# Reordered loads, LayerNorm and residuals in a decoder layer on eight cores, a new layout of the convolution taps, and constant matmuls ahead of the first tokens

### Which function is being tuned?

```python
def hybrid_layer(x, conv_prev, pool_prev, pos0, ...):
    x = x + 0.5 * swiglu(rmsnorm(x, g1), w1g, w1u, w1d)
    h = rmsnorm(x, gm)
    z = h @ w_in + b_in
    u = z[..., :C_CONV] * jax.nn.sigmoid(z[..., C_CONV:2 * C_CONV])
    p_in = z[..., 2 * C_CONV:]
    u_ext = jnp.concatenate([conv_prev.astype(u.dtype), u], axis=1)
    c = depthwise_causal_conv(u_ext, w_dw, b_dw)
    c = jax.nn.silu(layernorm(c, ln_g, ln_b))
    p_ext = jnp.concatenate([pool_prev.astype(p_in.dtype), p_in], axis=1)
    q = multiscale_pool(p_ext, pos0, w_pool, pool_scale)
    x = x + jnp.concatenate([c, q], axis=-1) @ w_out + b_out
    x = x + 0.5 * swiglu(rmsnorm(x, g2), w2g, w2u, w2d)
    return x, u_ext[:, -CONV_HIST:], p_ext[:, -POOL_HIST:]
```

### Which lines change?

The statistics of LayerNorm for group 1, and all its steps on ScalarE and VectorE, are placed one block earlier, and its last tile is finished inside the down phase rather than in the output projection. In the output projection both residuals of a block come ahead of the normalisation of the block before, and the final norm of block 7 is moved behind the two residuals of block 8. The taps of the convolution lie in SBUF by channel group instead of by tap, and VectorE does 10 instead of 6 of group 1's tap steps ahead of the output projection. The load of token block 4 (and so of those behind it) waits for block 2, the second weight for block 4 instead of block 5, and ScalarE's order of squares and copies for blocks 4 to 7 is another. TensorE multiplies a constant matrix of 128x128 72 times before the first transposes, and 6 times after each of the first four blocks.

```diff
-LN_AT = (4, 3)
+LN_AT = (4, 2)
...
+            def warm(count):
+
+                for _ in range(count):
+                    e.matmul(psu[1][:, 0:128], lhsT=ones_ln[:, :], rhs=ones_ln[:, :], start=True, stop=True)
+
+            e.wait_ge(v_const.s, v_const.at(1))
+            warm(72)
             e.wait_ge(v_const.s, v_const.total())
             for b in range(4):
                 transpose(("n1", b))
+                warm(6)
...
             def ln_second(i):
 
-                if i == 2:
+                if i == 1:
                     ln_copies(1, 0)
-                elif i == 3:
+                elif i == 2:
                     ln_mean(1, 0)
                     ln_copies(1, 1)
                     ln_std(1, 0)
-                elif i == 4:
+                elif i == 3:
                     ln_mean(1, 1)
                     ln_copies(1, 2)
+                    ln_std(1, 1)
+                elif i == 4:
+                    ln_out(1, 0)
                 elif i == 5:
-                    ln_std(1, 1)
-                    ln_out(1, 0)
                     ln_mean(1, 2)
-                elif i == 6:
                     ln_std(1, 2)
                     ln_out(1, 1)
+                elif i == 7:
+                    ln_out(1, 2)
...
             deviation(("n1", 4))
-            for b in range(5, 8):
-                deviation(("n1", b))
-                if b < 7:
-                    evacuate(("n1", b - 1))
+            deviation(("n1", 5))
+            deviation(("n1", 6))
+            evacuate(("n1", 4))
+            deviation(("n1", 7))
+            evacuate(("n1", 5))
...
-                if i == 1:
-                    ln_out(1, 2)
...
-                    ins = e.scalar_tensor_tensor(out=acc, in0=ubuf[:, c, k:k + Np], scalar=cc(C_WDW + k * 4 + c), in1=acc, op0=ALU.mult, op1=ALU.add)
+                    ins = e.scalar_tensor_tensor(out=acc, in0=ubuf[:, c, k:k + Np], scalar=cc(C_WDW + c * CONV_W + k), in1=acc, op0=ALU.mult, op1=ALU.add)
...
-                taps = consts[:, C_WDW:C_WDW + 4 * CONV_W].rearrange("p (k c) -> p c k", c=4)[:, c, :]
+                taps = consts[:, C_WDW + c * CONV_W:C_WDW + (c + 1) * CONV_W]
...
             def beside_second(n):
 
-                if n < 6:
-                    conv(3 - n % 2 if n < 5 else len(pending["conv"]))
+                if n < 4:
+                    conv(3 - n % 2 if n < 3 else len(pending["conv"]))
+                elif n == 6:
+                    ln_var(1, 0)
+                elif n == 7:
+                    ln_inverse(1, 0)
                 elif n == 8:
-                    ln_var(1, 0)
+                    ln_scale(1, 0)
...
-                    if i == 1 and f == 1:
+                    if i == 1 and f == 1 and (G, b) != (0, BLOCKS[0][-1]):
                         finish(v)
 
             def out_phase(G):
                 for i, b in enumerate(BLOCKS[G]):
                     v = ("out", b)
                     residual(v, 0, ("o", b, 0), 1.0)
+                    residual(v, 1, ("o", b, 1), 1.0)
                     if i:
                         normalise(("out", b - 1))
-                    residual(v, 1, ("o", b, 1), 1.0)
-                    if G == 1 and i == 0:
-                        ln_scale(1, 2)
-                    elif G == 1 and i == 1:
-                        ln_shift(1, 2)
+                    elif G == 1:
+                        finish(("d2", b - 1))
                 normalise(v)
...
             pending["conv"] = [x for x in conv_order if x[0] == 1]
-            conv(6)
+            conv(10)
...
             cast_load()
-            e.wait_ge(*x_landed(("n1", 5)))
+            e.wait_ge(*x_landed(("n1", 4)))
             cast_load()
...
+                if v == ("n1", 4):
+
+                    e.wait_ge(*x_landed(("n1", 2)))
```

More of the change, by code:

```diff
@@ L1065, in beside_second @@
             def beside_second(n):
-                if n < 6:
-                    conv(3 - n % 2 if n < 5 else len(pending["conv"]))
+                if n < 4:
[4 more added lines that the diff above has]
+                    ln_inverse(1, 0)
                 elif n == 8:
-                    ln_var(1, 0)
+                    ln_scale(1, 0)
                 elif n == 9:
[L1072 to L1075, removed]
                     ln_var(1, 1)
                     ln_shift(1, 0)
+                elif n == 10:
+                    ln_inverse(1, 1)
+                elif n == 11:
+                    ln_scale(1, 1)
                 elif n == 12:
[L1079 to L1082, removed]
                     ln_var(1, 2)
                     ln_shift(1, 1)
+                elif n == 13:
+                    ln_inverse(1, 2)
+                elif n == 14:
+                    ln_scale(1, 2)
                 elif n == 15:
-                    ln_inverse(1, 2)
+                    ln_shift(1, 2)
             def down_phase(f, G):
@@ L1317, in _consts_array @@
     wdw = np.asarray(inp["w_dw"][0], np.float32)
-    for k in range(CONV_W):
-        put(C_WDW + k * 4, wdw[k])
+    for i in range(4):
+        c[:, C_WDW + i * CONV_W:C_WDW + (i + 1) * CONV_W] = wdw[:, i * 128:(i + 1) * 128].T
     return c
```

### What does the profiler show before the change?

How to read it: one execution, slowest core, us unless ns; L and a number is a source line. 1 busy time by engine, 2 the same in 40 slices (tenths; PEclk the granted TensorE clock), 3 DMA queues, 4 the chain that set the end, 5 groups by cost and what they waited for, 6 DMA issues and landing times.

```text
span 1213.4 us, 18673 instructions; the slowest of 8 cores (1211.2 to 1213.4 us)
## 1 busy us (share of the span) xinstructions
PE 1167.9 (96%) x6364; PEld 607.9 (50%) x6364; DVE 643.8 (53%) x787; ACT 400.3 (33%) x685; POOL 98.7 (8%) x178
## 2 busy tenths in 40 slices
PE   4999999999999999999998999999997999999997
PEld 2444444454466666445663444444443566666443
DVE  3233322221398899867296788888566422222232
ACT  5368412234413211252744412211346511111111
POOL 2000000010111110001000111111000100000000
PEclk9899999999999999999999999999999999999999
DMA  8999843379666664325955999766348974444331
GB/s 211 191 212 204 184 71 87 107 148 190 112 104 105 105 107 71 103 93 119 200 98 168 214 151 138 113 115 119 122 106 228 238 145 70 70 70 70 88 91 47
DMA packets 44649, 157.30 MB, mean 130 GB/s; under 512 B 5760, under 2 KB 6912, under 8 KB 44528
## 3 DMA queue, kind: packets, MB, share of 16 engines
q0 software_dynamic: 25136, 90.68, 46.8%
q1 hardware_dynamic: 13200, 43.71, 11.9%
q10 hardware_dynamic: 6224, 21.71, 4.5%
HBM read 211.60 MB, written 36.37 MB: 204 GB/s over the span
## 4 chain that ended last, share of the span: by engine, by line
PE 89%; ACT 4%; issue 3%; DVE 2%; DMA 2%; ACTq 1%; DVEq 0%; SPq 0%; POOLq 0%
PE psg L480 29%; PE psu L485 29%; PE psd L518 26%; ACT sb_xn L711 2%; PE psd L539 2%; DVE sb_stg L923 1%; PE psd L562 1%; PE pst L574 1%; DMA sb_w<-wgu 1%; DMA sb_stg<-xp 1%; ACTq L444 0%; ACT sb_xa L719 0%; ACT sb_sd L713 0%; PE psd L582 0%; ACT sb_xb L766 0%
## 5 line engine op out<-in xcount | busy, mean ns | idle before, releaser
L518 PE MATMUL psd<-sb_w,sb_h 128*128 128x512 bf16 (+1 forms) x1496 | 326.1, 379 | 0.0
L899 DVE TENSOR_TENSOR sb_h<-psu,sb_sg 128x368 bf16<-128x368 f32 (+1 forms) x220 | 131.8, 599 | 266.6 <-PE psu L485 255.3
L676 ACT ACTIVATE sb_sg<-psg 128x368 f32<-128x368 f32 (+1 forms) x220 | 115.6, 526 | 416.7 <-PE psg L480 416.6
L518 PEld LDWEIGHTS psd<-sb_w,sb_h 128*128 128x128 bf16 (+1 forms) x1496 | 147.6, 99 | 171.7
L480 PE MATMUL psg<-sb_xb,sb_w 128*128 128x368 bf16 x1200 | 211.5, 319 | 0.8 <-ACT sb_sg L676 0.5
L485 PE MATMUL psu<-sb_xb,sb_w 128*128 128x368 bf16 x1200 | 211.5, 319 | 0.0
L480 PE MATMUL psg<-sb_xa,sb_w 128*128 128x512 bf16 x800 | 192.3, 384 | 5.8 <-ACT sb_xa L719 3.0
L485 PE MATMUL psu<-sb_xa,sb_w 128*128 128x512 bf16 x800 | 190.6, 381 | 0.0
L711 ACT ACTIVATE sb_xn<-sb_stg 128x1024 bf16<-128x1024 f32 (+1 forms) x68 | 71.7, 1054 | 278.2 <-DVE sb_stg L923 271.3
L480 PEld LDWEIGHTS psg<-sb_xb,sb_w 128*128 128x128 bf16 x1200 | 117.0, 98 | 70.9 <-issue 1.3
L485 PEld LDWEIGHTS psu<-sb_xb,sb_w 128*128 128x128 bf16 x1200 | 117.4, 98 | 69.6
(11 more groups left out here) (99 smaller groups left out, 558.6 us busy)
## 6 DMA issues: line engine op xcount, KB each, us to landing
sb_w<-wgu POOLq DMA_DIRECT2D x88, 512.0 KB, 14.8
sb_w<-wd POOLq DMA_DIRECT2D x44, 512.0 KB, 6.0
xr<-sb_stg ACTq DMA_DIRECT2D x32, 512.0 KB, 3.6
sb_stg<-xr SPq DMA_DIRECT2D x32, 512.0 KB, 4.8
sb_stg<-xp SPq DMA_DIRECT2D x30, 512.0 KB, 10.4
xr<-bout POOLq DMA_DIRECT2D x16, 512.0 KB, 9.4
sb_w<-win POOLq DMA_DIRECT2D x12, 512.0 KB, 16.8
yp<-sb_stg SPq DMA_DIRECT2D x8, 512.0 KB, 2.6
```

Of the source, the lines that this page charges most:

```text
L518: ins = e.matmul(psd[DNO[x] % 2][0:rows, :], lhsT=h[:, j, c0:c0 + rows], rhs=flat_w(n0, flat), start=(j == 0), stop=(j == JC - 1))
L676: e.activation(out=dst[:, 0:N], in_=psg[UNIT_NO[u] % 2][:, 0:N], func=AF.Silu).then_inc(a_g.s, 1)
L899: e.tensor_tensor(out=h[:, j, c0:c0 + N], in0=psu[UNIT_NO[u] % 2][:, 0:N], in1=sg_t[k][:, 0:N], op=ALU.mult).then_inc(v_un.s, 1)
```

### What were the times without the change?

| what | value |
|---|---|
| median of 3 runs | 1215.75 us (1215.07 to 1271.07) |
| the profiled execution's own time | 1214.91 us |
| its span, slowest core | 1213.4 us (cores 1211.2 to 1213.4) |
| PE busy | 1167.9 us, 96% |
| DVE busy | 643.8 us, 53% |
| ACT busy | 400.3 us, 33% |
| POOL busy | 98.7 us, 8% |
| chain that ended last | PE 89%, ACT 4%, issue 3%, DVE 2%, DMA 2% |

### Did it help?

Run time went down by 1.1%.

The changed kernel takes 1203.49 us (median; 1202.07 us the fastest run) against 1215.83 us: a ratio of 0.9893, 95% interval 0.9873 to 0.9912, so 12 to 13 us less. The profiled execution took 1202.07 us, and its spans lie between 1193.9 and 1200.4 us, where before they lay between 1211.2 and 1213.4 us. Some executions show a lowered clock on part of the cores and run long (1270 us in one of the four here): ratios and intervals leave them out, the medians keep them (without that one the changed kernel's is 1202.5 us), save for the strided taps, where they were most and the median is that of the others.

The account below looks back on a forecast made before the run. TensorE, busy for 96% of the span, was taken as the bound. The start's 4 us, 11 us of residual waits and 1 us of slow clock, less 1 us for returning boundary waits, gave 1200.5 us, range 1193 to 1209.

Parts of the forecast that it names:

- TensorE is the bound: Whole kernel: TensorE, busy 96% of the span, leads the waits; only idle stretches and low-clock matmuls can give time.
- Both residuals ahead of the normalise: Output projections: with LayerNorm earlier and the norm postponed, to take away 11 of 12.9 us of matmul waits.
- the pause of 4.78 us: Output projection: TensorE's longest wait for a residual, behind a final norm and LayerNorm work on VectorE; counted among removable waits.
- 12.9 us of waits for residuals: Output projection: all waits of its matmuls for VectorE's residuals, in 13 pieces; 11 us were to go.
- The 1 us of slow clock: Output projection: four matmuls behind the longest wait ran at 1.86 us, usually 1.02; 1 us to be saved.
- The sum of 15 us: Whole kernel: 4 us from the start, 11 of residual waits, 1 of slow clock, less 1 for returning boundary waits.
- 1 us was to be lost: Deduction from the forecast gain: 1 us for boundary waits that come back.
- The four extra tap steps: Before the first residual at 641 us: cost about 4.9 us of VectorE, paid by about 6.4 us from the tap layout.
- The start is worth 4 us: First units and token tiles: reordered loads and ScalarE work plus warm matmuls gain 4 us.
- the second token tile: Start: to come about 2.5 us forward; warm matmuls to spare perhaps half of 3.0 us of low clock around it.
- the first unit: First gate_up unit: eight matmuls in 3.57 us, 1.89 at full clock; gain mostly eaten by the second weight's wait.
- The strongest way to the other side: Products stay at 3.79 us, the wait at 641 grows 4.9 us with half clock, early weights come late: 1219 us.

Follow-up runs that it names:

- the strided taps: The changed kernel with the 31 taps of a channel group 16 bytes apart in SBUF again, the ten tap steps kept: 1212.9 us, ratio 0.9975.

### Why was the prediction right, and where it was off?

The forecast was 1200.5 us, within 2% with a chance of 0.92; it became 1203.5 us, and the direction and the mechanism held. The main cause of the gain is the order of work around the two output projections, VectorE's above all: with the whole start put back as it was, the kernel still took 1204.9 us, 10.9 of the 12.3 us below the 1215.8 us of before. Inside that, the order of the two residuals alone is worth 4.5 us. How the rest divides is open, for single steps put back (1.4, 4.5 and 0.9 us) do not add up to 12.3 us, and no run puts the order and the LayerNorm back together.

- *TensorE is the bound, so only its idle time and its low clock can give time.* Right. The second FFN of group 0, in which TensorE hardly waits, took 227.4 us on every core before and after, and all the gain lies at the two projections, the start and the tail.

- *Both residuals ahead of the normalise free the projections' matmuls.* Right. VectorE did a block's second residual only behind the normalise of the block before; that waited for ScalarE's square and root, and these for that block's own second residual: a loop of 4.31 us a block against 3.90 us of TensorE's own work. With only this order put back the kernel took 1207.9 us, 4.5 us more. The stretch from group 1's convolution to the end of group 0's projection went from 59.9 to 56.0 us, on all cores alike.

- *LayerNorm one block earlier and the postponed final norm remove the pause of 4.78 us and the slow matmuls behind it.* The pause went, the time did not come in full. This is the term that was mis-sized: of 12.9 us of waits for residuals 11 were to go, and 8.0 went between the slowest cores (12.9 to 4.9 us; 6.8 us on core 5 against itself). The 1 us of slow clock did not come there either: the matmuls behind the old pause lost 1.3 us to the half clock, those behind the new wait 1.7 us. Where TensorE runs through group 1's projection without a pause, the blocks' stores and reloads, with weight loads beside them, no longer keep up: a reload took 11.8 us instead of 7.7, and the residuals of blocks 14 and 15 waited for it. With three weight loads held back the reload took 5.8 us, the waits vanished and the kernel took 1198.3 us. With LayerNorm and the final norm alone back in their old places the pause of 4.78 us returned, the reload waits went, and the kernel took 1204.4 us, only 0.9 us more. So in this change their place is worth next to nothing at the slowest core, though 3.7 us on the mean of the cores; the likely reason is that the transfers take the time back where they come last.

- *The sum of 15 us.* It is what the mean of the eight cores gained (1212.8 to 1197.6 us), in part by terms that were off both ways: in the profiled executions the start gave 3.1 us for 4, the projections 3.9 + 8.1 = 12.0 us for 12, and the tail gave 0.7 us where 1 us was to be lost. The metric pays for the slowest, and the reload waits struck the cores unequally: the projection of group 1 took 42.0 to 45.9 us by core, and 40.9 to 41.0 us on all of them with the loads held. That the cores might spread was no term of the forecast.

- *The four extra tap steps cost 4.9 us of VectorE and the new tap layout pays 6.4 us.* Right: ten steps took 12.2 us against 7.4 us for six; a product of 1984 elements went from 3.79 to 2.23 us, 4 x 1.56 = 6.2 us in all. VectorE then waited 0.9 us for ScalarE among the steps, so that the first wait of the projection went only from 2.35 to 1.90 us. With the old layout put back and the ten steps kept the kernel took 1212.9 us, 9 to 10 us more, of which 7.3 us at that wait (5.25 us of wait and about 2 us of half clock behind it, core 1) and the rest in parts that differ between cores. The Trainium skill, page "SBUF — State Buffer", section "Door 1: The DMA port swizzle", says that each access that crosses to a new 16-byte line pays; the experiment agrees, with 1.91 ns an element at a stride of 16 bytes and 1.12 ns at 4 bytes.

- *The start is worth 4 us, half of it from the clock.* Mis-sized as well. On the mean of the cores it was 3.1 us (1.1 to 6.6 us, each core against itself); the second token tile, forecast 2.5 us earlier, began 1.7 us earlier (35.4 to 33.7 us). With the old start the kernel was 1.4 us slower, not told apart from nothing. The part about the constant matmuls was only half right: they do give the first unit the full clock (1.89 for 3.57 us, on six of eight cores), and this is swallowed by the wait for the second weight, as the prediction said; that they would also spare low clock later was not borne out, for four cores met it with them and four without. Without them the kernel took 1203.45 us, the same.

- *The strongest way to the other side was 1219 us: the products stay slow, the first wait of the projection grows by 4.9 us with half clock behind it, and the loads come late.* With the old layout alone put back the first two came true (7.15 us against 2.35 us before the change, and three slow groups of matmuls). It would have eaten three quarters of the gain, yet left the kernel 0.25% faster than before.

### What carries over to other kernels?

When the engine that bounds a kernel waits a little at every step, look for a loop across engines: moving one long instruction behind the short one that frees a buffer gave 4.5 us here, and the constant matmuls for the clock nothing. Before counting a removed pause as won, ask which transfers lived in its shadow, and move the traffic that can wait out of that stretch together with it. On several cores, look at the mean and at the spread: a wait that strikes them unequally hides a gain from the metric. Idle-time matmuls are worth their place only if the work behind them is not already held by a load.

### What did the runs show of the hardware?

- Full clock was kept over some gaps and lost over others. After 72 constant matmuls and 6.19 us of idle time the first eight transposes of core 5 took 1.01 us (granted clock 0.50), as in the kernel without the constant matmuls; on core 1, after 3.80 us of idle time, they took 0.61 us (granted clock 1.00), and after a further 0.52 us of idle time the next eight took 1.01 us. On core 5 the clock was up again before the first unit, after the groups of six between the transposes; no run leaves out the 72 alone.
- The same program met the clock differently on each core. Without the constant matmuls, after waits of 2.49 to 2.50 us, the second tile's eight matmuls took 1.89 us on cores 1, 3 and 6 and 2.90 to 3.21 us on cores 0, 2 and 4. The cores' arrival at group 1's convolution is spread over 3.5 us (3.0 us before the change); their first transposes start 1.9 us apart too (2.9 us before), and no run separates the two.
- Weight loads in the background slow the transfers beside them: with three of them out of the stretch, the median 512 KB reload fell from 11.8 to 5.8 us and the median store from 16.2 to 6.9 us (core 5).
- A reciprocal of 128x368 fp32 elements took VectorE 2.44 us where a product of as many took 0.54 us, and ScalarE's load of an activation table took 1.28 us ahead of the root that VectorE waited for: both stood ahead of the residual that ended the pause of 4.78 us (core 1, before the change).
